# Gate sums earlier in VectorE's order, and y and W_out of the last group split during the scores

### What does this kernel compute?

```python
shift, scale, gate = jnp.split(silu(c) @ w_ada + b_ada, 3, axis=-1)
h = _layernorm(x) * (1.0 + scale) + shift
proj = h @ w_in                      # 2048 x 1024 @ 1024 x 4104
aq, ak, av, ag, bq, bk, bv, bg, bf = jnp.split(proj, offsets, axis=-1)
# 4 heads A: p = softmax(q k + bias) for two maps; attn = p0 - lam * p1
#            o = rms_norm(attn @ v) * norm_g * (1 - lam_init)
# 8 heads B: softmax(q k + cf[q] - cf[k]) @ v, cf = cumsum(log_sigmoid(bf + b))
y = concat([ya * silu(ag), yb * silu(bg)]) @ w_out
x = _layernorm_affine(alpha * x + gate * y, ln_g, ln_b)
```

### What was edited?

Three things are changed. In groups 1 to 3 the third, fourth and fifth gate sum are each moved one place earlier in VectorE's order; the fifth now stands ahead of the end of `finish_group`, whose reciprocal has become `invert_denominator`. The queue of loads keeps its order. In the last group the buffers of W_out and y are placed anew, in parts of h that are read for the last time earlier, so that W_out's low part can take the place of its raw copy and y can be split by ScalarE and GpSimd during the second half of the scores. GpSimd then splits y (seven groups) and three blocks of W_out ahead of the last group's probability sums, and one block behind them; VectorE splits four blocks (3 to 6).

```diff
@@ -357,19 +358,19 @@
         HALF = GROUPS // 2
 
         def wo_raw(n):
-            return late_slot(late_lo, 0, n) if n < HALF else late_slot(late_hi, 1, n - HALF)
+            return late_slot(late_hi, 0, n) if n < HALF else late_slot(late_lo, 1, n - HALF)
 
         def wo_hi(n):
-            return late_slot(late_lo_r, 1, n) if n < HALF else late_slot(late_hi_r, 2, n - HALF)
+            return late_slot(late_hi_r, 1, n) if n < HALF else late_slot(late_hi_r, 2, n - HALF)
 
         def wo_lo(n):
-            return late_slot(late_lo_r, 2, n) if n < HALF else late_slot(late_lo_r, 3, n - HALF)
+            return late_slot(late_hi_r, 0, n) if n < HALF else late_slot(late_lo_r, 1, n - HALF)
 
         def y_hi(g):
-            return late_hi_r[:, g, 3 * CH:3 * CH + NQ]
+            return late_lo_r[:, g, 0:NQ]
 
         def y_lo(g):
-            return late_hi_r[:, g, 3 * CH + NQ:4 * CH]
+            return late_lo_r[:, g, NQ:CH]
 
         def halves(t):
             return t.rearrange("p (a b) -> p a b", a=2)
@@ -380,7 +381,7 @@
         gate_b = late_w_hi[:, 1, :]
         x_own_sb = [halves(k_t[:, rt * DM:(rt + 1) * DM]) for rt in range(2)]
         gain_b, bias_b = (halves(w_raw[:, i].rearrange("p k n -> p (k n)")) for i in (2, 1))
-        z_out = [wo_raw(HALF + rt) for rt in range(2)]
+        z_out = [late_slot(late_lo, 2, rt) for rt in range(2)]
 
         AHEAD = 3
 
@@ -418,7 +419,7 @@
 
         def wo_lo_on_dve(n):
 
-            return n < HALF
+            return HALF - 1 <= n < GROUPS - 1
 
         def wo_split(n):
 
@@ -607,17 +608,19 @@
 
             def split_wo_lo(n):
                 pool.wait_ge(wo_hi_done, n + 1)
-                pool.wait_ge(proj_done, len(JOBS))
                 pool.tensor_tensor(wo_lo(n), wo_raw(n), wo_hi(n).bitcast(F32), ALU.subtract).then_inc(wo_ready_p, 1)
 
-            for g in range(GROUPS):
+            for g in range(GROUPS - 1):
                 sum_probs(g)
-                if g + 1 < GROUPS:
-                    split_lo(block_of("Q", g + 1))
-                    split_lo(block_of("G", g + 1))
-            for n in range(GROUPS):
-                if not wo_lo_on_dve(n):
-                    split_wo_lo(n)
+                split_lo(block_of("Q", g + 1))
+                split_lo(block_of("G", g + 1))
+            for g in range(GROUPS - 1):
+                pool.wait_ge(yt_hi_done, g + 1)
+                pool.tensor_tensor(y_lo(g), y_t[:, g, :], y_hi(g).bitcast(F32), ALU.subtract).then_inc(yt_ready_p, 1)
+            for n in range(HALF - 1):
+                split_wo_lo(n)
+            sum_probs(GROUPS - 1)
+            split_wo_lo(GROUPS - 1)
 
 
         @block.scalar
@@ -780,9 +783,9 @@
             def split_y_hi(g):
                 if g == 0:
 
+                    act.wait_ge(proj_done, job("G", GROUPS - 1) + 1)
                     act.wait_ge(y_ready, A_HEADS)
                     act.wait_ge(po_read, GROUPS - 1)
-                    act.wait_ge(proj_done, len(JOBS))
                 if g == GROUPS - 1:
                     act.wait_ge(po_read, GROUPS)
                 act.activation(y_hi(g), y_t[:, g, :], ACT.Copy).then_inc(yt_hi_done, 1)
@@ -820,20 +823,20 @@
             gate_exponential(g)
             for t in range(NTT // 2, NTT):
                 take_scores(g, t)
+                if t + 1 < NTT:
+                    split_y_hi(t - NTT // 2)
             take_v(g, 1)
+            for n in range(HALF):
+                split_wo_hi(n)
             exponentials(g, range(2))
             take_v(g, 2)
-            split_wo_hi(0)
             exponentials(g, range(2, 10))
-            split_wo_hi(1)
+            split_wo_hi(HALF)
+            split_wo_hi(HALF + 1)
             take_v(g, 3)
             exponentials(g, range(10, NTT))
-            for n in range(2, HALF):
-                split_wo_hi(n)
-            for y in range(GROUPS - 1):
-                split_y_hi(y)
-            for n in range(HALF, GROUPS):
-                split_wo_hi(n)
+            split_wo_hi(HALF + 2)
+            split_wo_hi(HALF + 3)
             split_y_hi(GROUPS - 1)
             for hf in range(2):
                 u = use("GA", 0, hf)
@@ -1126,12 +1129,15 @@
                     dve.tensor_tensor(y_t[rows[1], g, :], both[rows[1], 1, :], inv[rows[1]], ALU.mult).then_inc(po_read, 1)
                     dve.wait_ge(po_read, g + 1)
                     return
-                dve.reciprocal(tmp, den[:, 0:NQ]).then_inc(dn_read, 1)
-                dve.wait_ge(dn_read, g + 1)
                 dve.wait_ge(po_done, g + 1)
                 dve.tensor_tensor(o_t, po[:, 0:NQ], tmp, ALU.mult).then_inc(po_read, 1)
                 dve.wait_ge(po_read, g + 1)
                 dve.tensor_tensor(tmp, o_t, o_t, ALU.mult).then_inc(sq_ready, 1)
+
+            def invert_denominator(g):
+
+                dve.reciprocal(tmp, misc[use("DN", g) % 2][:, 0:NQ]).then_inc(dn_read, 1)
+                dve.wait_ge(dn_read, g + 1)
 
             def mix_maps(g):
 
@@ -1164,11 +1170,10 @@
 
             def split_y_lo(g):
                 dve.wait_ge(yt_hi_done, g + 1)
-                dve.tensor_tensor(y_lo(g), y_t[:, g, :], y_hi(g).bitcast(F32), ALU.subtract).then_inc(yt_ready, 1)
+                dve.tensor_tensor(y_lo(g), y_t[:, g, :], y_hi(g).bitcast(F32), ALU.subtract).then_inc(yt_ready_d, 1)
 
             def split_wo_lo(n):
                 dve.wait_ge(wo_hi_done, n + 1)
-                dve.wait_ge(proj_done, job("V", GROUPS - 1, 2) + 1)
                 dve.tensor_tensor(wo_lo(n), wo_raw(n), wo_hi(n).bitcast(F32), ALU.subtract).then_inc(wo_ready_d, 1)
 
             def add_gate(n):
@@ -1212,23 +1217,26 @@
                     log_forget()
                 elif g <= A_HEADS:
                     normalize_head(g - 1)
+                if g == 2:
+                    take_gate_columns(0)
+                if step:
+                    add_gate(step + 2)
                 if kinds[g] == "A":
                     mix_maps(g)
                 silu_gate(g)
-                if g in (2, 4):
-                    take_gate_columns((g - 2) // 2)
+                if g == 4:
+                    take_gate_columns(1)
                 if step:
-                    add_gate(step + 2)
                     add_gate(step + 3)
+                if kinds[g] == "A":
+                    invert_denominator(g)
+                if step:
+                    add_gate(step + 4)
                 finish_group(g)
+                split_w_lo(block_of("V", g + 1))
                 if g == 0:
-                    split_w_lo(block_of("V", g + 1))
                     decay_columns()
                     add_gate(0)
-                    continue
-                if step:
-                    add_gate(step + 4)
-                split_w_lo(block_of("V", g + 1))
 
 
             g = GROUPS - 1
@@ -1240,17 +1248,12 @@
             subtract_max(g, range(6, 11))
             take_v(g, 2)
             subtract_max(g, range(11, NTT))
-            split_wo_lo(0)
+            split_wo_lo(HALF - 1)
+            take_v(g, 3)
+            split_wo_lo(HALF)
+            split_wo_lo(HALF + 1)
             silu_gate(g)
-            take_v(g, 3)
-            split_wo_lo(1)
-            split_y_lo(0)
-            split_y_lo(1)
-            split_wo_lo(2)
-            split_y_lo(2)
-            split_wo_lo(3)
-            for n in range(3, GROUPS - 1):
-                split_y_lo(n)
+            split_wo_lo(HALF + 2)
             finish_group(g)
             split_y_lo(GROUPS - 1)
             dve.wait_ge(rows_in, 64)
@@ -1558,7 +1561,7 @@
             def out_half(rt, g, hf):
                 dst = (proj if rt == 0 else st)[hf]
                 pe.wait_ge(*wo_split(g))
-                pe.wait_ge(yt_ready, g + 1)
+                pe.wait_ge(*((yt_ready_p, g + 1) if g + 1 < GROUPS else (yt_ready_d, 1)))
                 rows = slice(rt * P, (rt + 1) * P)
                 pe.matmul(dst[:, :], y_hi(g)[:, rows], wo_hi(g)[:, hf, :], start=(g == 0), stop=False)
                 pe.matmul(dst[:, :], y_hi(g)[:, rows], wo_lo(g)[:, hf, :], start=False, stop=False)
```

More of the change, by code:

```diff
@@ L310, in build @@
         yt_hi_done = sem("yt_hi_done")
-        yt_ready = sem("yt_ready")
+        yt_ready_p = sem("yt_ready_p")
+        yt_ready_d = sem("yt_ready_d")
         gate_row = sem("gate_row")
```

### What did one profiled run look like?

One profiled execution on the slowest core, in us unless ns is written; L12 is line 12 of the kernel. 1 busy time (PEld: TensorE's weight loads), 2 busy tenths in 40 slices (PEclk: granted clock), 3 DMA queues, 4 the chain that ended last, 5 costly groups with the idle time before them and its releaser, 6 DMA issues.

```text
span 691.0 us, 8913 instructions; the slowest of 8 cores (681.7 to 691.0 us)
## 1 busy us (share of the span) xinstructions
PE 635.2 (92%) x3080; PEld 501.1 (73%) x3080; DVE 431.8 (62%) x973; ACT 252.6 (37%) x579; POOL 188.7 (27%) x203
## 2 busy tenths in 40 slices
PE   1677999999999979997999999999999999999995
PEld 0255777888688858886788778787878787878773
DVE  5588864566657745875568585526632564164987
ACT  2335754340443033422342254216420553053900
POOL 0113681170107010611034013401250116010760
PEclk9978999999999989999899999999999999999998
DMA  8997001030202030203001200101010101006401
GB/s 242 334 329 209 1 1 61 1 77 1 76 16 77 15 92 0 92 1 106 1 24 69 84 9 3 59 1 61 1 62 0 62 0 62 1 30 183 184 0 62
DMA packets 20269, 46.53 MB, mean 67 GB/s; under 512 B 1920, under 2 KB 6272, under 8 KB 20224
## 3 DMA queue, kind: packets, MB, share of 16 engines
q1 hardware_dynamic: 20224, 45.95, 21.0%
HBM read 44.90 MB, written 1.05 MB: 66 GB/s over the span
## 4 chain that ended last, share of the span: by engine, by line
PE 79%; DVE 9%; DMA 4%; ACT 3%; issue 2%; SPq 1%; POOL 0%; DVEq 0%; ACTq 0%
PE proj L1389 19%; PE proj L1390 18%; PE proj L1391 18%; PE st L1457 9%; PE po L1499 3%; DMA w_ada_sb<-in_w_ada 2%; PE po L1495 2%; PE misc L1480 2%; DMA y_t<-in_w_gate 2%; DVE late_hi_r L1167 1%; DVE k_t L937 1%; PE po L1473 1%; PE st L1319 1%; PE misc L1505 1%; DVE h_hi L895 1%
## 5 line engine op out<-in xcount | busy, mean ns | idle before, releaser
L1389 PE MATMUL proj<-h_hi,w_hi 128*128 128x512 f32 (+1 forms) x608 | 279.0, 459 | 7.9 <-DVE w_lo L908 7.9
L1390 PE MATMUL proj<-h_lo,w_hi 128*128 128x512 f32 (+1 forms) x608 | 226.6, 373 | 0.0
L1391 PE MATMUL proj<-h_hi,w_lo 128*128 128x512 f32 (+1 forms) x608 | 226.4, 372 | 0.0
L1389 PEld LDWEIGHTS proj<-h_hi,w_hi 128*128 128x128 f32 x608 | 116.1, 191 | 34.5 <-issue 10.8
L1390 PEld LDWEIGHTS proj<-h_lo,w_hi 128*128 128x128 f32 x608 | 116.1, 191 | 23.6 <-issue 10.6
L1391 PEld LDWEIGHTS proj<-h_hi,w_lo 128*128 128x128 f32 x608 | 115.3, 190 | 20.9
L567 POOL TENSOR_TENSOR w_lo<-w_raw,w_hi 128x512 fp32r<-128x512 f32 x32 | 41.6, 1321 | 191.8 <-ACT w_hi L642 191.8
L605 POOL TENSOR_TENSOR acc_den<-scores,acc_den 128x448 f32<-128x448 f32 (+6 forms) x112 | 87.9, 785 | 16.9 <-ACT scores L713 0.7
L1457 PE MATMUL st<-q_pad,k_t 128*128 128x512 f32 (+15 forms) x256 | 84.4, 412 | 7.1 <-ACT q_pad L675 6.5
L666 ACT ACTIVATE k_t<-proj 128x512 f32<-128x512 f32 x32 | 19.1, 597 | 164.5 <-PE proj L1391 161.1
L1457 PEld LDWEIGHTS st<-q_pad,k_t 128*128 128x128 f32 x256 | 48.5, 192 | 19.8 <-ACT q_pad L675 7.8
(11 more groups left out here) (203 smaller groups left out, 831.2 us busy)
## 6 DMA issues: line engine op xcount, KB each, us to landing
w_raw<-in_w_blocks SPq DMA_DIRECT2D x32, 512.0 KB, 3.7
w_ada_sb<-in_w_ada SPq DMA_DIRECT2D x16, 512.0 KB, 17.0
early_hi<-in_x SPq DMA_DIRECT2D x8, 512.0 KB, 12.7
y_t<-in_w_gate SPq DMA_DIRECT2D x16, 256.0 KB, 3.6
late_lo<-in_x SPq DMA_DIRECT2D x4, 512.0 KB, 11.4
late_lo<-in_w_out SPq DMA_DIRECT2D x4, 512.0 KB, 6.8
late_hi<-in_w_out SPq DMA_DIRECT2D x4, 512.0 KB, 7.6
y_t<-in_x SPq DMA_DIRECT2D x2, 512.0 KB, 18.8
```

Source lines behind the costliest of these rows:

```text
L1389: pe.matmul(out_ap, w_hi[:, b % 2, k, :], hi, start=(k == 0), stop=False)
L1390: pe.matmul(out_ap, w_hi[:, b % 2, k, :], lo, start=False, stop=False)
L1391: ins = pe.matmul(out_ap, w_lo[:, b % 3, k, :], hi, start=False, stop=(k == KT - 1))
```

### How fast was the old version?

| what | before |
|---|---|
| median of 3 runs | 689.5 us (689.12 to 690.72) |
| profiled execution: own time, span of slowest core | 692.87 us, 691.0 us |
| TensorE matmul busy | 635.2 us (92%) |
| VectorE, ScalarE, GpSimd busy | 431.8, 252.6, 188.7 us |
| mean granted clock of the slowest core | 0.971 |
| TensorE at L1389 waiting for VectorE's w_lo L908, 130 to 620 us | 7.9 us, 3 times, longest 3.4 |
| fifth gate load of group 1 (L511): issued; its sum starts | 243.23; 247.61 us |
| GpSimd's sums of the last group's probabilities (L605) | 642.45 to 657.65 us |
| TensorE's last matmul ends, end of span | about 682.4, 691.0 us |

### Faster or slower?

New time over old: 1.0074, so slower.

The changed kernel takes 694.18 us (median of 4 runs, 693.82 to 696.04) against 689.31 us before (688.37 to 690.72): a ratio of 1.0074, 95% interval 1.0049 to 1.0099, slower by about 4.9 us. The forecast was 692.4 us, slower, with 689.8 to 695.6 as its range.

The account below looks back on a forecast made before the run. TensorE, busy 92% of the span, was taken as the bound. 689.5 + 3.0 (waits) + 1.3 (clock) - 0.9 (last group) gives 692.9; likeliest single case, without most of the clock term, 692.4 us, range 689.8 to 695.6.

Parts of the forecast that it names:

- The added wait: Groups 1 to 3: the head's finish falls between the late fifth gate sum and V's low split; 1.0 us each, +3.0.
- its rival: Strongest other side: splits run faster once GpSimd is done, a stage costs only 0.6 (+1.8); 689.2 us; chance of faster 0.10.
- wait between groups only for V's low split: Between groups TensorE waits only where V's low split on VectorE comes late: three waits, 7.9 us, longest 3.4.
- The clock: Third stage, 392 to 406 us: its longer wait may lower TensorE's clock, about 3 us at somewhat under one in two: +1.3.
- The other gate moves: The other gate sums move into VectorE idle time, which no TensorE wait ends on: 0.
- The last group: At the end: earlier y and W_out splits remove waits of 1.16 and 0.18 us, V's copy wait grows about 0.4: -0.9.
- The copy of V: Last group: ScalarE splits two W_out blocks just ahead of V's last copy, lengthening the 0.78 us wait by about 0.4.
- no other gap to give back: Last group: beyond the terms summing to -0.9, TensorE has no other gap there to give back.
- its case on the other side: End gives 2.1 us, with the clock dip around 646 us gone; stages cost +1.8; 689.2 us; chance of faster 0.10.
- the likeliest case: Whole kernel: the likeliest single case, without most of the clock term, is 692.4 us; chance of slower 0.70.

### Why was the prediction right, and where its sizes were off?

**The main cause.** The kernel got slower because the fifth gate sum, whose load lands 4 to 6 us after the K projection ends, was put ahead of the head's finish, which had used that time; finish and low split of V then both run after the load, and TensorE waits for the split. With this one sum put back and all else kept, the kernel took 687.6 us, ratio 0.9954 to before, against 1.0074 with it: about 8.3 us for the one move, give or take 2. With the split of V put ahead of the sum, or with the sum's load issued earlier, no wait for the split was left and the kernel took 677.0 and 676.7 us. The forecast named this step and its direction, and the time lies in its range.

On core 4 of the changed kernel VectorE idled 9.93 us ahead of the sum, to 247.46 us, though TensorE had ended the K projection, and with it all that the finish waits for, at about 242 us. The Trainium skill, page "TensorE: Matmul & The Clock Gate", section "Architectural detail: the array is 16× 32×32, not 1× 128×128", states that VectorE's queue is strict FIFO; the trace agrees, since the ready finish did not pass the waiting sum.

**The added wait.** For the finish that now stands between sum and split the forecast put 1.0 us on each of the three stages with such a sum (groups 1 to 3). The mean wait over eight cores went from 1.9 to 3.0 us a stage in the two profiles, of which that of before lies above its kernel's ordinary time, and from 1.3 to 3.0 against the kernel with the sum put back. So 1.0 was too small; 1.7 us is the price of the move. It is not the same everywhere: the slowest core, from which the forecast was read, had waits of 3.2, 3.4 and 1.4 us before, and the slowest one after has 3.5, 3.1 and 3.3. It has two parts (VectorE splits V's weight block in two halves, and TensorE waits for the first): the finish and its gaps take 1.4 us between sum and split instead of the 0.9 that was summed from undisturbed durations (249.83 - 247.46 = 2.37 us from sum to split on the slowest core, its sum stretched as well; 2.08 us on others, against 0.67 with the sum directly ahead), and the split now starts behind the start of GpSimd's. In the trace of the kernel with the sum put back, VectorE's first half took 0.7 us where it started 0.14 us ahead of GpSimd, and 1.76 us where it started 0.07 us behind. The forecast did allow for GpSimd, but as a mean stretch, and in its rival it had the splits run faster once GpSimd was done; in 21 of the changed kernel's 24 stages (eight cores) the half that TensorE waits for started inside GpSimd's second half and took 1.75 us; only in three, whose load landed latest, it started after GpSimd had ended and took 0.68 us. With the sum put back it took 0.68 us in 7 of 24.

A stage of the changed kernel of the common kind (core 1, group 2: the sum, the first half of VectorE's split, GpSimd's split; TensorE waited 2.85 us):

```profile
318.41 0.75 DVE L1186 SCALAR_TENSOR_TENSOR y_t<-y_t,silu_c 128x512 f32<-128x512 f32 x1 [8.55 <-DMA y_t<-in_w_gate]
320.49 1.75 DVE L911 TENSOR_TENSOR w_lo<-w_raw,w_hi 128x512 fp32r<-128x512 f32 x1
318.97 2.72 POOL L568 TENSOR_TENSOR w_lo<-w_raw,w_hi 128x512 fp32r<-128x512 f32 x2 [24.72 <-ACT w_hi L645]
```

One reading of the forecast was wrong without harm: TensorE was said to wait between groups only for V's low split. On its slowest core before it also waited 5.9 us, seven times 0.9 at most, for ScalarE's copy of Q; after the change it is the same 5.9 us, so it cancels.

The Trainium skill, page "SBUF — State Buffer", section "Who interferes with whom", says of VectorE and GpSimd that "Issue order, not op shape, decides who blocks", and that a VectorE instruction with two SBUF inputs contends with a GpSimd instruction that reads SBUF. The trace agrees, with 0.7 against 1.76 us for one instruction, to within the 0.02 us by which VectorE could begin second and still take 0.7.

**The clock.** The forecast gave 1.3 us to the chance, somewhat under one in two, that the third stage, which had kept its clock on the slowest core, would lose it. In the stretch that it named, 392 to 406 us, the clock went from 1.00 to 0.88 on the slowest core. Where the waits are gone the three stages take 204.8 us; the changed kernel's 220.8 us less its 9.0 us of waits is 211.8, so 7.0 us are lost beside the waits. With the sum put back it is 211.7 - 3.9 - 204.8 = 3.0 us. So the move costs about 4.0 us there, three times what was put down. The granted clock can account for it: it stayed full in 14 of the 24 stages with the sum put back, in none of the changed kernel, and in all 24 of each kernel without the waits. The missing share of the clock times the length of the stages comes to 7.7 us a core in the changed kernel and 2.4 us with the sum put back, estimates from above, since TensorE is not at work in all of that time; their difference, 5.3 us, covers the 4.0. How much is clock alone was not run separately. Two stages show it most plainly: group 3 of the kernel before took 69.6 us on core 0 with a wait of 1.4 us and the clock kept, and 72.7 us on core 5 with a wait of 1.6 us and the clock lost (0.82 over 19 us).

**The other gate moves.** The third sum now stands ahead of the mixing of the two maps and the gate's silu; the fourth has in fact kept its place behind the silu. The forecast gave them nothing. With the fifth sum put back the kernel is 3.2 us faster than before (0.0046 of 690), and the last part accounts for 2.3 of these; the 0.9 left is within the interval (about 1.2 us either way). The single profiles would say more, 211.7 against 215.8 us, but the profiled execution of before was 3.6 us over its own median. By the mean over the eight cores of the timed runs on one chip, 683.0 us before and 680.4 with the sum put back, the gain is 2.6, of which the last part has 2.3. Nothing is shown beyond zero.

**The last group.** The forecast was a gain of 0.9 us; it is 2.3 (the part from the last group's row-maximum reduction to VectorE's last instruction went from 53.6 to 51.2 us on every core, and stayed at 53.6 with the new order of the gate sums and the old last group). Two steps missed. The copy of V was to come 0.4 us later behind ScalarE's split of W_out; the wait ahead of V's turn stayed 0.8 us, since the second W_out block was done 0.3 us before V was ready. And TensorE was said to have no other gap to give back, which took it for the bound: the last part took 53.5 to 53.6 us on all eight cores of the kernel before, although their clocks differed there (in the four microseconds about the last V projection's end 0.88 on core 1, 0.81 on cores 4 and 5, 1.00 on cores 0, 6 and 7). What set it was VectorE, at work without a gap from its last subtraction to the last group's y, with the y splits stretched to 5.99 us for four beside GpSimd; on core 1 the chain that ended last runs over VectorE from 652 us to that y, and over ScalarE's exponentials and splits for the 5 us ahead of it. The forecast had an outcome of 2.1 us for the end only in its case on the other side, and tied it to a clock dip that would go; the gain came, but the dip had no part in it, as the cores without one took 53.6 us too. Now GpSimd has split y during the scores, VectorE idles 3.00 us before its reciprocal of the last denominator, and TensorE sets the end.

```profile
657.00 5.99 DVE L1167 TENSOR_TENSOR late_hi_r<-y_t,late_hi_r 128x256 fp32r<-128x256 f32 x4
662.91 1.74 DVE L1121 RECIPROCAL work<-misc 64x256 f32<-64x256 f32 x1
```

The two rows above are VectorE before (core 1), the row below is VectorE after (core 4).

```profile
662.68 1.75 DVE L1124 RECIPROCAL work<-misc 64x256 f32<-64x256 f32 x1 [3.00 <-PE misc L1508]
```

**The sum.** Waits and clock were put at 3.0 + 1.3 us and cost 8.3; the last group was put at -0.9 and gave 2.3. The two errors have opposite signs and partly cancel, so that the time fell well inside the range is in part luck. 8.3 - 2.3 - 0.9 = 5.1 us by the kernel's ratios, where the 0.9 is what the ratios leave over and no step of its own, against 4.9 measured and 2.9 forecast for the likeliest case.

The metric hides a part of the loss. It is the slowest of eight cores, and in the kernel before the cores differ by 10 us in a run (683.0 us in the mean, 688.0 the slowest), since the waits for the split are anything from 0.2 to 4.5 us by core and stage. In the changed kernel every stage has a wait of 2.8 us or more, and the cores differ by 5 us (690.3 and 692.7, on another chip). The mean core lost about 7 us where the slowest lost 5.

### What carries over to other kernels?

Before work is moved into an idle place of an in-order engine, ask what ends its wait: an operation whose load lands late holds back everything behind it, so whatever releases the bounding engine belongs ahead of it, or the load belongs earlier in its queue. Either of these two, a swap of lines in the changed kernel, brought it from 694.2 to 677.0 and 676.7 us, 2% below the kernel before (0.3% of it from the new last group), where with the late load and the sum ahead of the finish it had been 0.7% slower. Where two engines slow each other, look at who starts first, since a shift of two tenths of a microsecond more than doubled the duration that mattered (0.7 to 1.76 us).

### What did the runs show of the hardware that was not expected?

Two like instructions of VectorE (128x512, both inputs in SBUF) took 0.7 or 1.76 us, by whether VectorE began 0.14 us before GpSimd's like instruction or 0.07 us after it. Over 48 stages of two kernels the change lies between 0.02 and 0.03 us behind GpSimd's start.

A wait of TensorE for VectorE's split of 0.3 us left TensorE's clock at full in every stage seen. After waits of 1.4 to 1.9 us the stage took 69.6 us in two stages of the kernel before and over 71 in the other 11, with the mean clock of the 19 us from the split on at 1.00, 0.91 or 0.82; with the fifth sum put back the clock stayed full in 6 such stages and fell in 7, and it stayed full after one wait of 2.45 us. After waits of 2.8 us and more it fell in every stage of the changed kernel. What decides between the cases after the shorter waits was not found.

Around the last V projection, where TensorE waits 0.8 us for ScalarE's copy of V, the clock was lowered on five of the eight cores of the kernel before (0.81 to 0.91 over four microseconds) and was 1.00 on the other three. After the change it was 1.00 on all eight. The new last group is not shown to be the reason: with the old last group and the new order of the gate sums it was 1.00 on all eight cores too, after the same wait. The first window is of before (core 1), the second of after (core 4); what decides it is open.

```profile
646.90:650.90 4.00, 3.60 (x11) 2.04 (x12) 3.90 (x5) 4.00 (x12) 3.53 (x4) 0.88 0.10 42
```

```profile
650.40:654.40 4.00, 3.82 (x13) 2.21 (x14) 3.92 (x4) 3.04 (x9) 3.71 (x3) 1.00 0.51 199
```
